# Retrieval: all 16 value rows of a turn on TensorE through diagonal matrices

### What is the reference?

```python
def expert_block(args):                       # 128 tokens, 128 experts each, D = 1024
    tb, eb, gb = args
    act = gelu(einsum('td,ted->te', tb, expert_u[eb]))       # dots
    return einsum('te,ted->td', gb * act, expert_v[eb])      # weighted sum of value rows
x = x + peer_ffn(...)                         # in float32
```

### What does the change do?

VectorE's accumulation of 4 rows in 16, its buffer `acc`, and TensorE's product that adds `acc` to the banks are gone. ScalarE makes 16 diagonal matrices per turn in place of 12 (one more quarter of `hT` holds them), and TensorE takes all 16 rows. The buffers of value rows are now released by TensorE alone, and the last product of a token tile closes the banks. VectorE waits for that product's count before it copies the banks to x. The gathers, their order, the ring and the dots stay.

```diff
-        diag = hT[:, 0:3, :].rearrange("p a (b n) -> p (a b) n", n=P)
+        diag = hT[:, 0:4, :].rearrange("p a (b n) -> p (a b) n", n=P)
-        acc = xn[:, 1, :]
...
-               "free_v": LAT * (PICKS + NV * RUN), "free_p": LAT * NP * RUN,
-               "diag_ready": LAT * NP * RUN}
+               "free_v": LAT * PICKS, "free_p": LAT * PICKS,
+               "diag_ready": LAT * PICKS}
...
-            by_dve = stage * (SPAN + NV * RUNS) + u * HALF + w * NV // 2
-            by_pe = stage * NP * RUNS + w * NP // 2
+            by_dve = stage * SPAN + u * HALF
+            by_pe = stage * SPAN + w * HALF
...
-                            for n, j in enumerate(PROWS):
+                            for j in range(ROWS):
...
                                 for half in range(2):
-                                    last = nc.tensor.matmul(outs[half][:, :], diag[:, n, :],
+                                    last = nc.tensor.matmul(outs[half][:, :], diag[:, j, :],
                                                             expert[j][:, half * CH:(half + 1) * CH],
...
-                    pe.wait_ge(S["acc_ready"], me.at(t + 1, "acc_ready"))
-                    for half in range(2):
-                        last = nc.tensor.matmul(outs[half][:, :], eye[:, :], acc[:, half * CH:(half + 1) * CH],
-                                                start=False, stop=True, skip_group_check=True)
-                    fill("acc", last)
...
-                        for n, j in enumerate(PROWS):
+                        for j in range(ROWS):
...
-                            nc.scalar.activation(diag[:, n, :], eye[:, :], ACT.Copy,
+                            nc.scalar.activation(diag[:, j, :], eye[:, :], ACT.Copy,
...
-                    for run in range(RUNS):
-                        for j in VROWS:
-                            k = c * SPAN + run * ROWS + j
-                            dve.wait_ge(row_in[j], me.at(16 * (stage * 2 * RUNS + RUNS + run + 1), "row_in"))
-                            v.scalar_tensor_tensor(acc, expert[j], dots[:, t, k:k + 1], acc,
-                                                   ALU.mult, ALU.add).then_inc(S["free_v"], 1)
-                            flush()
-                            next(parts, None)
                     for _ in parts:
                         pass
...
-                    dve.wait_ge(filled["acc"], me.next("acc"))
+                    dve.wait_ge(S["free_p"], me.at((u + 1) * PICKS, "free_p"))
```

More of the change, by code:

```diff
@@ L234, in build @@
         SECOND = {"BxTv": 4, "BxTs": 4, "proj": 36, "ff": 1, "sk": 1, "Bs": 32, "BpT": 24, "Bo": 4,
-                  "yT": 4, "mg": 8, "By": 4, "q2": 16, "sc": 8, "acc": 2}
+                  "yT": 4, "mg": 8, "By": 4, "q2": 16, "sc": 8}
         filled = {f: sem("filled_" + f) for f in FIRST + list(SECOND)}
@@ L250, in build @@
         row_in = [sem(f"row_in{i}") for i in range(ROWS)]
-        VROWS = [j for j in range(ROWS) if j % 4 == 3]
-        PROWS = [j for j in range(ROWS) if j % 4 != 3]
-        NV, NP, RUN = len(VROWS), len(PROWS), PICKS // ROWS
+        RUN = PICKS // ROWS
         STAGES = [(t, c) for t in range(LAT) for c in range(4)]
@@ L260, in build @@
                "Bpv": 24, "y_ready": 4, "mT_ready": 8, "lam_z": 1, "lam_e": 1, "gate_z": 8,
-               "gate_e": 8, "picked": 8, "dotted": 8, "acted": 8, "weighed": 8, "acc_ready": 2,
+               "gate_e": 8, "picked": 8, "dotted": 8, "acted": 8, "weighed": 8,
                "small_in": 6 * 16, "gain_in": 16,
-               "free_v": LAT * (PICKS + NV * RUN), "free_p": LAT * NP * RUN,
-               "diag_ready": LAT * NP * RUN}
+               "free_v": LAT * PICKS, "free_p": LAT * PICKS,
+               "diag_ready": LAT * PICKS}
         S = {f: sem(f) for f in PER}
@@ L976, in _ @@
                             turn = (t * 4 + c) * RUNS + run
-                            for n, j in enumerate(PROWS):
+                            for j in range(ROWS):
                                 pe.wait_ge(row_in[j], me.at(16 * (turn // RUNS * 2 * RUNS + RUNS + run + 1), "row_in"))
-                                pe.wait_ge(S["diag_ready"], me.at(turn * NP + n + 1, "diag_ready"))
+                                pe.wait_ge(S["diag_ready"], me.at(turn * ROWS + j + 1, "diag_ready"))
                                 for half in range(2):
-                                    last = nc.tensor.matmul(outs[half][:, :], diag[:, n, :],
+                                    last = nc.tensor.matmul(outs[half][:, :], diag[:, j, :],
                                                             expert[j][:, half * CH:(half + 1) * CH],
-                                                            start=False, stop=False, skip_group_check=True)
+                                                            start=False, stop=turn % (4 * RUNS) == 4 * RUNS - 1 and j == ROWS - 1,
+                                                            skip_group_check=True)
                                 last.then_inc(S["free_p"], 1)
-                    pe.wait_ge(S["acc_ready"], me.at(t + 1, "acc_ready"))
-                    for half in range(2):
-                        last = nc.tensor.matmul(outs[half][:, :], eye[:, :], acc[:, half * CH:(half + 1) * CH],
-                                                start=False, stop=True, skip_group_check=True)
-                    fill("acc", last)
         @block.scalar
@@ L1223, in _ @@
                         turn = stage * RUNS + run
-                        for n, j in enumerate(PROWS):
+                        for j in range(ROWS):
                             if turn:
-                                act.wait_ge(S["free_p"], me.at((turn - 1) * NP + n + 1, "free_p"))
+                                act.wait_ge(S["free_p"], me.at((turn - 1) * ROWS + j + 1, "free_p"))
                             k = c * SPAN + run * ROWS + j
-                            nc.scalar.activation(diag[:, n, :], eye[:, :], ACT.Copy,
+                            nc.scalar.activation(diag[:, j, :], eye[:, :], ACT.Copy,
                                                  scale=dots[:, t, k:k + 1]).then_inc(S["diag_ready"], 1)
@@ L1729, in _ @@
                     next(parts, None)
[L1730 to L1734, removed]
                     dve.wait_ge(S["acted"], me.at(stage + 1, "acted"))
@@ L1750, in _ @@
                         dve.drain().then_inc(scratch_free, 1)
-                    if c == 3:
-                        flush().then_inc(S["acc_ready"], 1)
                 for u in range(LAT):
-                    dve.wait_ge(filled["acc"], me.next("acc"))
+                    dve.wait_ge(S["free_p"], me.at((u + 1) * PICKS, "free_p"))
                     for half in range(2):
                         last = v.tensor_copy(x[:, u, half * CH:(half + 1) * CH], bank[2 * u + half][:, :])
-                    free("acc", last)
                 v.tensor_scalar(layerE[:, :], layerE[:, :], float(NE), None, ALU.add)
```

### Where does the old version spend its time?

The page is one execution under the profiler, slowest core; times in us unless marked ns, Lnnn a source line. Parts: engine busy times, 40 slices in busy tenths (PEclk is TensorE's granted clock), DMA queues, the critical chain, the costliest instruction groups (busy, mean ns, idle before and its releaser), DMA issues.

```text
span 3452.1 us, 30589 instructions
## 1 busy us (share of the span) xinstructions
PE 2388.3 (69%) x9831; PEld 1555.6 (45%) x9831; DVE 1767.5 (51%) x3784; ACT 704.7 (20%) x1334; POOL 1118.7 (32%) x1103
## 2 busy tenths in 40 slices
PE   5599799998989899865443335559987543334555
PEld 1356577996569767652211112227766221111222
DVE  1134456764456521256667766442124667776654
ACT  1123233332323226011111001112501111000111
POOL 1000000000000000036666667750002666676665
PEclk9798899999889999987766677779999776667777
DMA  9320278643224432359989999972233999999997
GB/s 369 65 89 2 83 291 264 221 179 108 73 108 186 165 122 98 122 195 346 341 334 334 348 343 345 350 288 98 99 122 140 339 337 341 337 356 345 345 332 285
DMA packets 263140, 797.54 MB, mean 231 GB/s; under 512 B 20793, under 2 KB 23065, under 8 KB 262976
## 3 DMA queue, kind: packets, MB, share of 16 engines
q0 software_dynamic: 151264, 542.69, 43.1%
q1 hardware_dynamic: 110736, 250.62, 19.9%
q10 hardware_dynamic: 976, 2.22, 0.2%
HBM read 793.60 MB, written 1.84 MB: 230 GB/s over the span
## 4 chain that ended last, share of the span: by engine, by line
PE 54%; DVE 22%; POOL 8%; issue 8%; DMA 5%; DVEq 1%; ACT 1%; ACTq 0%; POOLq 0%; SPq 0%
PE bank L564 23%; PE bank L768 8%; POOL big L503 8%; PE bank L981 8%; PE bank L785 8%; DVE hT L1711 7%; DVE xn L1711 7%; DMA ring<-in_w_mod 2%; DMA big<-in_expert_u,picks 2%; DVEq L1239 1%; PE bank L690 1%; DMA big<-in_expert_v,picks 1%; PE bank L584 1%; DVE ring L1654 1%; DVE xn L1266 1%
## 5 line engine op out<-in xcount | busy, mean ns | idle before, releaser
L981 PE MATMUL bank<-big,hT 128*128 128x512 f32 x1536 | 697.4, 617 | 854.1 <-ACT hT L1228 854.1
L981 PEld LDWEIGHTS bank<-big,hT 128*128 128x128 f32 x1536 | 303.5, 199 | 1248.0 <-ACT hT L1228 875.6
L503 POOL DMA_INDIRECT big<-in_expert_u,picks x512 | 548.6, 1072 | 825.4 <-DVE picks L1698 617.3
L503 POOL DMA_INDIRECT big<-in_expert_v,picks x512 | 528.1, 1032 | 316.6 <-issue 147.6
L564 PE MATMUL bank<-hT,ring 128*128 128x256 f32 x1792 | 406.2, 385 | 6.9 <-ACT hT L1137 3.1
L1743 DVE SCALAR_TENSOR_TENSOR xn<-big,dots,xn 128x1024 f32<-128x1024 f32 x128 | 165.2, 1291 | 478.4 <-DMA big<-in_expert_v,picks 474.0
L564 PEld LDWEIGHTS bank<-hT,ring 128*128 128x128 f32 x1792 | 341.0, 193 | 54.3 <-issue 8.7
L1711 DVE CUSTOM_DVE_ANT_0 xn<-big,gate 128x1024 f32<-128x1024 f32 x256 | 313.8, 1226 | 88.4 <-DMA big<-in_expert_u,picks 58.3
L1711 DVE CUSTOM_DVE_ANT_0 hT<-big,gate 128x1024 f32<-128x1024 f32 x256 | 313.0, 1223 | 21.2 <-DMA big<-in_expert_u,picks 14.2
L564 PE MATMUL bank<-ring,hT 128*128 128x512 f32 (+1 forms) x736 | 293.5, 559 | 36.6 <-issue 33.2
L1476 DVE TENSOR_TENSOR w_lo<-ring,w_hi 128x1024 fp32r<-128x1024 f32 x192 | 233.7, 1222 | 144.7 <-ACT w_hi L1129 143.6
(11 more groups left out here) (244 smaller groups left out, 2753.1 us busy)
## 6 DMA issues: line engine op xcount, KB each, us to landing
ring<-in_w_ff SPq DMA_DIRECT2D x48, 2048.0 KB, 7.5
ring<-in_w_in SPq DMA_DIRECT2D x26, 2048.0 KB, 9.1
ring<-in_w_mod SPq DMA_DIRECT2D x24, 2048.0 KB, 12.8
ring<-in_w_out SPq DMA_DIRECT2D x8, 2048.0 KB, 7.8
ring<-in_w_query SPq DMA_DIRECT2D x8, 2048.0 KB, 11.8
big<-in_expert_u,picks POOLq DMA_INDIRECT x512, 6.3
big<-in_expert_v,picks POOLq DMA_INDIRECT x512, 6.2
ring<-in_w_diff_o SPq DMA_DIRECT2D x2, 2048.0 KB, 7.6
```

Of the source, the lines that this page charges most:

```text
L503: pool.indirect_dma_start(out=expert[s], out_offset=None, in_=tables[v], in_offset=bass.IndirectOffsetOnAxis(ap=picks[:, t, k:k + 1], axis=0),
L981: last = nc.tensor.matmul(outs[half][:, :], diag[:, n, :], expert[j][:, half * CH:(half + 1) * CH], start=False, stop=False, skip_group_ch ...
```

### How fast was the old version?

| | |
|---|---|
| median of 3 runs | 3460.22 us (3456.41 to 3461.89) |
| the profiled execution: own time, span | 3453.8 us, 3452.1 us |
| TensorE, matmuls busy | 2388.3 us (69%) x9831 |
| VectorE busy | 1767.5 us (51%) |
| ScalarE busy | 704.7 us (20%) |
| GpSimd busy | 1118.7 us (32%) |
| chain that ended last, by engine | PE 54%; DVE 22%; POOL 8%; issue 8%; DMA 5% |

### What was predicted before the run?

It took TensorE, full in the value half, as the bound: about 8.5 x 14 = 119 us for later dots plus 12 us twice, 143 us, less a few for gathers colliding less, gave 3598 us, range 3562 to 3630.

### Faster or slower?

The edit cost 4.5% of the run time.

| | before | after |
|---|---|---|
| median | 3460.39 us (3456.41 to 3461.89) | 3611.97 us (3609.69 to 3628.2) |
| ratio of the two, 95% interval | | 1.045 (1.0418 to 1.0482) |
| profiled execution, span | 3452.1 us | 3608.0 us |
| TensorE, matmuls busy | 2388.3 us (69%) | 2596.0 us (72%) |
| VectorE busy | 1767.5 us (51%) | 1604.3 us (44%) |

A forecast was written before the change was run, and what follows sets the result against it.

The forecast's parts named there:

- The rate of a row: In the value half, TensorE takes 4 instructions of 0.43 us per row, 1.72 us; 8 more rows add 13.8 us per stage.
- the third batch of 8 value rows: In the value half, the next dots' first gathers need its buffers: free after 33.14 us before, 44.1 us after.
- The first term that was off: Next stage's dots start moves from 41.3 or 42.5 us to 50.4 us: 8 to 9 us per stage, about 119 us.
- The 6.3 us from issue to first dot: Between value and dots halves, the first dot follows its gather's issue by 6.3 us, added to 44.1 us.
- gathers that collide less: In the dots half, they shorten some waits, so a few us come off the 143 us sum.
- the second batch of dot rows: In the dots half, it waits for all 32 value rows, 57.9 us, landing by about 64 us; VectorE arrives no sooner.
- The end of a layer: In each layer's last stage, the value half ends at 57.9 us instead of 44.1 + 1.9: 12 us, twice.
- a way to no loss: In the stages, gathers alone set the time and hide TensorE's longer run: 3454 us; chance of within 0.2%, 0.02.

### Why was the prediction right in direction and size, and where two terms were off?

A stage of the retrieval has two halves. In the dots half VectorE takes the 32 dot products. In the value half, which begins with TensorE's first product of the stage, the 32 value rows are added up, and it lasts until the first dot of the next stage. Rows are gathered in batches of 8, and GpSimd issues a batch once the rows that held its buffers have been used.

The main cause of the measured outcome: in the value half TensorE already worked without a gap, and the change gave it a third more rows (32 in place of 24, at 1.72 us each). Cutting four rows of 16 to 32 columns in the changed kernel, with the rest of those rows left out of the sum and everything else of the change kept, took the time from 3611.97 us to 3446.9, level with the kernel before in the same session (3454.55 us).

- Forecast: 3598 us, range 3562 to 3630. Measured: 3611.97.
- The rate of a row, 1.72 us, held: GpSimd's batches now start 13.7 us apart, which is 8 rows. TensorE ran at full clock in nearly all of the value half, before and after (mean granted clock 0.95 in both), so the clock had no part in the loss that shows. A row is four instructions of 0.43 us. At 2.4 GHz 0.43 us is about 1030 clock periods for 512 columns, and each product is two instructions, so about 4 periods per column. The Trainium skill, "FP8 and Floating Point Precision", section "TensorE Precision Notes", says that true FP32 takes four passes through the array; the trace agrees.
- The forecast held that the dots start later because their first gathers need the buffers of the third batch of 8 value rows. In the changed kernel this is so: the first gather of the next dots waited 4.08 us for TensorE and left 45.1 us after TensorE's first product in the stage, where the buffers were forecast to be free at 44.1. For the kernel before, the forecast read the same release out of the chain of waits, and there it did not yet bind: in 13 of 14 stages that gather left 1.0 to 2.9 us after the product that frees its buffers, where the changed kernel takes 0.8. The sum was not hurt, as it goes by the measured start of the dots.
- The first term that was off: the dots start. It was to move by 8 to 9 us; over the seven stages of the first layer that dots follow it moved from 41.9 to 48.8 us on average, 6.9 us. The 6.3 us from issue to first dot, taken from the crowded queue of before, were 4.1 us: the transfers were busy for 0.54 of the two us from 1942 on, when the gather was issued, where they had been busy for 1.00 from 1908 on in the kernel before.
- The second failed the other way: the forecast took the dots half as no longer than before, and took a few us off the total for gathers that collide less. It grew, by 3.3 us in the stage shown. The first gather lands early, but in another stage the second dot then waits 1.18 us and the fourth 0.69, so much of what the early landing gave goes back. Over the first six stages of the first layer VectorE waited about 3 us for gathers within the dots half, where it had waited 0.3. The forecast also held that the second batch of dot rows, which waits for all 32 value rows, lands before VectorE gets to it. This failed, if narrowly: in all 14 stages the first gather of that batch waited for TensorE, 1.6 to 3.8 us (before, GpSimd stood idle there for at most 0.8 us), in the stage read dot 13 waited 0.51 us for one of its gathers, and the chain of waits passes there. With the four rows cut short the dots half shown is 57.4 us instead of 59.6.
- Together: a stage grew by 9.4 us in the first layer and 10.1 in the second, where 8.5 was forecast, for 13.8 us more work of TensorE. Over 14 stages that is 136 us against 119. How the rest divides between the first batch of dot rows and the second was not tried by itself.
- The end of a layer was priced at 12 us, twice. The stretch from the last gelu of the first layer to the first of the second grew by 13.1 us, and from the last gelu to the end of the program by 11.0: 24.1 us together.
- Some of the closeness is luck. From the first gelu to the end the program grew by 160 us in the profiled executions, where the terms of the forecast gave 143, less a few. The part of the program ahead of the first gelu, where none of these edits changes the work, came out 4.5 us shorter in the kernel after (1569.4 us against 1573.9), and it ran from 1569.4 to 1580.3 us over the six kernels profiled. A difference of a few us between two kernels can come from there.
- The forecast also named a way to no loss, in which the gathers alone set the stage and TensorE's longer run hides behind them. It was half true. The gathers do set a floor: with only half of each row's columns multiplied the value half took 37.1 us and the kernel 3383.0. But the value half was 41.3 us even before, and about 70% of the work added to TensorE went onto the path.

What VectorE was relieved of, 128 accumulations of 1.29 us, was worth nothing that shows. Before, its last accumulation of a stage waited some 4 us for the last value row's gather, and in 13 of 14 stages the first dot followed it by 0.2 to 0.35 us, so it stood right ahead of the dots. But the gathers of the dots landed at about the same time: with all accumulations gone and the four rows cut short, the first dot of the first layer's stages started 42.0 us after TensorE's first product on average, where it had been 41.9.

### What carries over to other kernels?

Read the busy share in the stretch where a change acts, not over the program: 69% for TensorE and 51% for VectorE said nothing, while in the value half TensorE was at 100% and VectorE at 28% (11.76 of 41.31 us). The Trainium skill, "Perfetto Trace Analysis", section "Optimization Strategy", says that some kernels have several regimes between which the most contended engine changes; here both traces show it, as in the dots half it is VectorE (52.52 of 56.29 us before, 52.96 of 59.56 after). When two engines share a stream through a ring of buffers, price a shift by the release that the next transfers wait for, and ask of every batch whether its release will bind after the change, even where it did not before. Look for the bend on both sides: with two rows in 16 more on TensorE (14 in place of 12) the kernel took 78 us more, with two fewer 25 us less.

### What did the runs show of the hardware?

A gather's way from issue to first use was not a constant. The first gather of a dots half took 6.3 us to its dot in the kernel before, with a transfer share of 0.88 in the value half of the stage ahead. It took 4.1 us in the kernel after, at 0.77 and after a pause of 4.08 us in the issues. Three gathers later it was back at about 6 us, as the fourth dot, which waited for this gather, started at 1952.34:

```profile
1946.26 0.95 POOL L500 DMA_INDIRECT big<-in_expert_u,picks  x1 [0.30 <-issue]
```

A term of this kind should be taken from a stretch as busy as the one that the change will make.
